# The end of the feed-forward block: squares on ScalarE, pair sums on GpSimd, the norm weight ahead of the root, square root with reciprocal, two output transfers

## The edit

The squares move from VectorE to ScalarE, with one instruction for each tile, and GpSimd adds them in pairs, so that TensorE sums four tiles and not eight. While this goes on, VectorE writes `h` times the norm weight into a new buffer `y_out`. ScalarE takes a square root in place of the logarithm and the exponential, and its table is loaded earlier, behind the copies out of PSUM. VectorE takes the reciprocal of the root and multiplies `y_out` by it in two instructions of four tiles each, and SyncE stores each half with one transfer.

```diff
-STORED = {"m": 16 * 2, "ssd": 16 * 3, "ml": 16 * 4, "y": 16 * (4 + KD)}
+HALVES = 2
+STORED = {"m": 16 * 2, "ssd": 16 * 3, "ml": 16 * 4, "y": 16 * (4 + HALVES)}
...
+        out = ctx.enter_context(nc.sbuf_tensor("y_out", [P, KD, OWN], F32))
...
+        def half_of(n):
+            return slice(n * KD // HALVES, (n + 1) * KD // HALVES)
...
-            for i in range(KD):
-                sp.wait_ge(y_ready, i + 1)
-                sp.dma_start(o["y"][:, i, :], h[:, i, OWN0:M]).then_inc(o["stored"], 16)
+            for n in range(HALVES):
+                sp.wait_ge(y_ready, n + 1)
+                sp.dma_start(o["y"][:, half_of(n), :], out[:, half_of(n), :]).then_inc(o["stored"], 16)
             sp.wait_ge(o["stored"], STORED["y"])
...
-            for i in range(KD):
-                pe.wait_ge(sq_ready, i + 1)
-                m = pe.matmul(ss[:, 0:OWN], const(k, "ones"), ssq[:, i, :], start=(i == 0), stop=(i == KD - 1))
+            for i in range(0, KD, 2):
+                pe.wait_ge(pair_ready, i // 2 + 1)
+                m = pe.matmul(ss[:, 0:OWN], const(k, "ones"), ssq[:, i, :], start=(i == 0), stop=(i == KD - 2))
             m.then_inc(ss_done, 1)
...
-            act.activation(spare[:, :], const(k, "eps"), ACT.Ln)
+            act.activation(spare[:, :], const(k, "eps"), ACT.Sqrt)
+            for i in range(KD):
+                act.wait_ge(h_ready, 2 * (i + 1))
+                act.activation(ssq[:, i, :], h[:, i, OWN0:M], ACT.Square).then_inc(sq_ready, 1)
             act.wait_ge(ss_done, 1)
-            act.activation(rstd_y[:, :], ss[:, 0:OWN], ACT.Ln, bias=const(k, "eps"), scale=1.0 / D).then_inc(log, 1)
-            act.wait_ge(log, 1)
-            act.activation(rstd_y[:, :], rstd_y[:, :], ACT.Exp, scale=-0.5).then_inc(rstd_ready, 1)
+            act.activation(rstd_y[:, :], ss[:, 0:OWN], ACT.Sqrt, bias=const(k, "eps"), scale=1.0 / D
+                           ).then_inc(root_ready, 1)
...
                 for s, t in ((1, slice(0, OWN_L)), (0, slice(OWN_L, OWN))):
-                    link.put(dve.scalar_tensor_tensor(out=hq[:, t], in0=d[:, t], scalar=k["mod"][:, 40 + i, s:s + 1],
-                                                      in1=hq[:, t], op0=ALU.mult, op1=ALU.add))
-                link.sync()
-                dve.tensor_tensor(ssq[:, i, :], hq, hq, ALU.mult).then_inc(sq_ready, 1)
-            dve.wait_ge(rstd_ready, 1)
+                    dve.scalar_tensor_tensor(out=hq[:, t], in0=d[:, t], scalar=k["mod"][:, 40 + i, s:s + 1],
+                                             in1=hq[:, t], op0=ALU.mult, op1=ALU.add).then_inc(h_ready, 1)
+            dve.wait_ge(h_ready, 2 * KD)
             for i in range(KD):
-                hq = h[:, i, OWN0:M]
-                dve.scalar_tensor_tensor(out=hq, in0=hq, scalar=col(k, "final_norm", i), in1=rstd_y[:, :], op0=ALU.mult,
-                                         op1=ALU.mult).then_inc(y_ready, 1)
+                link.put(dve.tensor_scalar(out[:, i, :], h[:, i, OWN0:M], col(k, "final_norm", i), None, ALU.mult))
+            dve.wait_ge(root_ready, 1)
+            link(dve.reciprocal(rstd_y[:, :], rstd_y[:, :]))
+            for n in range(HALVES):
+                x = out[:, half_of(n), :]
+                dve.tensor_tensor(x, x, spread(rstd_y[:, :].unsqueeze(1), [P, KD // HALVES, OWN]),
+                                  ALU.mult).then_inc(y_ready, 1)
...
             pool.wait_ge(f_lo, FT)
+            for i in range(0, KD, 2):
+                pool.wait_ge(sq_ready, i + 2)
+                pool.tensor_tensor(ssq[:, i, :], ssq[:, i, :], ssq[:, i + 1, :], ALU.add).then_inc(pair_ready, 1)
```

More of the change, by code:

```diff
@@ L2966, in ffn @@
         d_in = open_sems(nc, *[f"u_d_in{i}" for i in range(DR)])
-        sq_ready, ss_done, log, rstd_ready, y_ready, v_half, d_out_a, d_out_v, turned = open_sems(
-            nc, *["n3_" + n for n in ("sq", "ss", "log", "rstd", "y", "v_half", "d_out_a", "d_out_v", "turned")])
+        sq_ready, ss_done, h_ready, root_ready, y_ready, v_half, d_out_a, d_out_v, turned = open_sems(
+            nc, *["n3_" + n for n in ("sq", "ss", "h", "root", "y", "v_half", "d_out_a", "d_out_v", "turned")])
+        pair_ready, = open_sems(nc, "n3_pair")
         block = ctx.enter_context(nc.Block(no_gpsimd_drain=True))
```

## What the kernel has to compute

```python
D_MODEL = 1024
EPS = 1e-6

def rmsnorm(x, w):
    xf = x.astype(jnp.float32)
    y = xf * lax.rsqrt(jnp.mean(xf * xf, axis=-1, keepdims=True) + EPS)
    return y.astype(x.dtype) * w

def trunk_layer(h, mod, lp, states, on_grid):
    ...
    u = rmsnorm(h, lp['norm_ffn']) * (1.0 + scale2) + shift2
    h = h + gate2 * conv_ffn(u, lp, on_grid)
    return h, new_states

# at the end, for context tokens and latent tokens alike
y = rmsnorm(h, final_norm)
```

## Where the time went without the edit

| what | before |
|---|---|
| median of 3 runs | 1038.84 us (1038.62 to 1053.94) |
| the profiled execution, its own time | 1035.18 us |
| its span, slowest core (core 2) | 1033.2 us |
| spans of the 8 cores | 1025.5 to 1033.2 us |
| granted clock, median of each die | 0.931 and 0.930 |
| VectorE takes the first tile of the down result (L3250) | from 1014.77 us |
| VectorE, the two updates of one tile together (L3250) | 0.49 us; every 0.75 us a tile |
| VectorE, the square of one tile (L3253) | 311 ns, the last from 1020.56 us |
| last turning product of TensorE (L3072) starts; the run of L3076 behind it | 1018.12 us; 1018.66 us |
| VectorE product of 128x512 in f32 (L2546) | 680 ns |
| 8 output transfers: packets, bytes | 1152 packets, 0.60 MB, all under 2 KB |
| DMA engines active for them | about 1026.0 to 1029.9 us |

### Profiler output for the unedited kernel

One profiled execution on the slowest core, in us unless ns is written; L12 is line 12 of the kernel. 1 busy time (PEld: TensorE's weight loads), 2 busy tenths in 40 slices (PEclk: granted clock), 3 DMA queues, 4 the chain that ended last, 5 costly groups with the idle time before them and its releaser, 6 DMA issues. The chain is left out here.

```text
span 1033.2 us, 14582 instructions; the slowest of 8 cores (1025.5 to 1033.2 us)
## 1 busy us (share of the span) xinstructions
PE 897.8 (87%) x5612; PEld 787.3 (76%) x5612; DVE 556.9 (54%) x951; ACT 436.1 (42%) x852; POOL 166.8 (16%) x195
## 2 busy tenths in 40 slices
PE   3689999988999999998758968786897968999995
PEld 1278999978989998887437857675797867898883
DVE  2534367673223340100447734597558579999983
ACT  4353332222136541211461327445654465656551
POOL 0300000000000320111512030101354301111110
PEclk9799999989999999999979788798898989999996
DMA  8743455454465679131972467302454246665610
GB/s 264 258 122 99 157 168 144 138 172 146 154 223 171 191 215 185 53 119 52 266 259 84 113 182 231 127 22 70 156 207 148 78 158 209 207 220 191 216 66 24
DMA packets 65893, 161.74 MB, mean 157 GB/s; under 512 B 6368, under 2 KB 31120, under 8 KB 64928
## 3 DMA queue, kind: packets, MB, share of 16 engines
q1 hardware_dynamic: 58000, 131.87, 41.8%
q0 software_dynamic: 7824, 28.94, 8.3%
HBM read 139.88 MB, written 20.91 MB: 156 GB/s over the span
## 5 line engine op out<-in xcount | busy, mean ns | idle before, releaser
L1083 DVE TENSOR_TENSOR wl<-raw,wh 128x1024 fp32r<-128x1024 f32 x46 | 56.3, 1225 | 162.5 <-ACT wh L967 162.4
L288 PE MATMUL acc<-uh,wh 128*128 128x402 f32 (+3 forms) x520 | 137.4, 329 | 2.7 <-issue 2.7
L288 PE MATMUL acc<-ul,wh 128*128 128x402 f32 (+3 forms) x520 | 135.2, 325 | 0.0
L288 PE MATMUL acc<-uh,wl 128*128 128x402 f32 (+3 forms) x520 | 135.1, 325 | 0.0
L288 PEld LDWEIGHTS acc<-uh,wh 128*128 128x128 f32 x520 | 96.9, 192 | 17.3 <-issue 17.0
L288 PEld LDWEIGHTS acc<-ul,wh 128*128 128x128 f32 x520 | 97.8, 191 | 0.0
L288 PEld LDWEIGHTS acc<-uh,wl 128*128 128x128 f32 x520 | 97.6, 191 | 0.0
L967 ACT ACTIVATE wh<-raw 128x1024 fp32r<-128x1024 f32 x46 | 48.6, 1059 | 102.0 <-DMA raw<-in_w_in_ch 96.3
L2799 PE MATMUL acc_o<-a_hi,wh_o 128*128 128x274 f32 x192 | 60.0, 312 | 12.5 <-DVE a_lo L2842 8.0
L3196 DVE SCALAR_TENSOR_TENSOR y<-gp,par,y 128x128 f32<-128x128 f32 (+1 forms) x176 | 64.9, 368 | 6.9 <-ACT gp L3108 1.4
L2799 PE MATMUL acc_o<-a_hi,wl_o 128*128 128x274 f32 x192 | 58.0, 302 | 0.0
(11 more groups left out here) (438 smaller groups left out, 2055.6 us busy)
## 6 DMA issues: line engine op xcount, KB each, us to landing
raw_u<-in_w_up SPq DMA_DIRECT2D x44, 512.0 KB, 5.1
raw<-in_w_in_ch SPq DMA_DIRECT2D x41, 512.0 KB, 6.3
raw<-in_w_ada SPq DMA_DIRECT2D x38, 512.0 KB, 6.7
raw<-in_w_o SPq DMA_DIRECT2D x24, 512.0 KB, 3.6
raw_d<-in_w_down SPq DMA_DIRECT2D x22, 512.0 KB, 5.3
mix_raw<-in_w_in_ch POOLq DMA_DIRECT2D x12, 512.0 KB, 4.2
scr_xbc<-branch POOLq DMA_DIRECT2D x10, 576.0 KB, 7.9
raw<-scr_xbc SPq DMA_DIRECT2D x9, 640.0 KB, 9.2
```

The source lines that it names most:

```text
L288: ins = pe.matmul(acc[:, bank, 0:n], w, act[:, kt, t0:t0 + n], start=(kt == 0 and s), stop=(last_k and e))
L1083: dve.tensor_tensor(lo, w, hi.bitcast(F32), ALU.subtract).then_inc(lo_done, 1)
```

## Measured

The edit saved 0.66% of the run time.

The changed kernel takes 1031.47 us (median of 6 runs, 1029.96 to 1034.16), beside 1038.73 us for the kernel before (6 runs). The ratio is 0.9934, with a 95% interval of 0.9915 to 0.9953, so 4.9 to 8.8 us less.

A forecast was written before the change was run, and what follows sets the result against it. The last 20 us were taken as a chain paced by TensorE, where every link counts; stores ending 1.8 to 2.9 us earlier gave 2.4 us off 1038.84, so 1036.4 us, range 1033.8 to 1038.9.

The forecast's parts named there:

- TensorE's sums set the pace, not the squares: End chain: channel sums behind the turning products set the pace; one sum left ends at 1021.7, not 1022.9, 1.2 us won.
- Table load and exponential out, reciprocal in: Behind the sum: table load (1.28 us) and exponential (0.33 us) leave the path, a reciprocal of about 1.06 us enters.
- The speed of the stores: Final output: two large stores at 180 to 260 GB/s end between 1027.0 and 1028.1, 1.8 to 2.9 us earlier.
- What follows the stores stays: End of the kernel: the time behind the stores was taken as unchanged, so no gain was forecast there.
- not all of the chain's gain need arrive: Last tile ready near 1024.8, not 1027.3; of these 2.5 us not all need reach the end, stores starting 0.7 us after 1024.0.
- The rival story: GpSimd's adds held up by VectorE, table load between square and root, large store gains nothing: 3 us lost, 1041.5; no chance given.

## Review

### Why the prediction was right in the chain and wrong in its size

The prediction forecast 2.4 us less; the median fell by 7.3 us. The tail, counted on each core from ScalarE's first copy of the last down product to the core's last instruction, became 5.85 us shorter in the mean of the eight cores. The direction was right, the size was not, and the miss lies in the stores: in their speed, and above all in the time behind their last packet, which the prediction left as it was.

**The main cause.** Two parts add up to the 5.85 us. The stores are the larger: with the kernel before storing four tiles at a time in two transfers (rows of 2336 bytes in each partition), and nothing else of the change, the tail fell from 21.25 to 18.14 us, 3.1 us. Behind stores of that kind the shorter chain brought the rest, from 18.14 to 15.40 us, 2.7 us. Taken in the other order, with the whole change but eight stores of one tile each (rows of 584 bytes), the chain brought 1.4 us and the stores 4.4; they are the larger part either way. By stretches, the first packet went out 1.5 us earlier, the packets took 1.7 us and not 4.0, and the core ended 0.85 us behind the last of them and not 2.9. What makes the stores good is the length of their rows: with the whole change in place and the same two transfers, but made of 584-byte rows in place of 2336-byte rows, the tail was 20.96 us in the mean (19.6 to 24.5), so that all but 0.3 us of the gain was gone, less than these tails spread. The number of transfers is not shown to matter: with 584-byte rows behind the new chain, two ended no earlier than eight (20.96 and 19.81 us).

**TensorE's sums set the pace, not the squares: right.** With the pair sums taken out, and the squares still on ScalarE, ScalarE started on the channel sum at 11.09 us of the tail, just as before the change. With pairs it starts at 9.70. The prediction said 1.2 us for this and it is 1.4. Two sizes in it were off and partly cancelled, which was luck: GpSimd's add of 146 columns was sized at about 0.8 us from one of 256 columns (905 ns) and took 0.44, and the last sum behind it was given 0.6 us and took 0.95 until the root began (1021.21 to 1022.16).

**Table load and exponential out, reciprocal in: right.** The reciprocal of 146 columns was estimated at 1.06 us and took 1.07. From the start of the root to the end of the last product the kernel before needed 4.39 us (1022.88 to 1027.27) and the changed one 2.95 (1022.16 to 1025.11). Together with the 1.4 us ahead of it the last product ends 2.8 us earlier; 2.5 had been forecast.

**The speed of the stores: wrong.** The prediction gave the new stores 180 to 260 GB/s, which is 2.3 to 3.3 us for 0.60 MB and lies in the range of the busier slices of the kernel before (up to 264). Those slices were no limit for wide rows: eight issues in 3.67 us fed 73 KB each 0.46 us, and in the first half of the transfer the engines were mostly idle between two of them. The two stores of 2336-byte rows took 1.67 to 1.77 us from their first packet to the end of their last, 339 to 359 GB/s, with up to 411 in a slice of 0.25 us. The Trainium skill, "DMA: Bandwidth & Descriptors", section "Specifications", has 435 GB/s as the ceiling of the fabric and about 358 GB/s as the limit of HBM for a core; the whole of this short store lies at the second of these, and single slices lie between the two.

**"What follows the stores stays": wrong, and the larger miss.** The prediction carried over, without a reason, what lay between the last packet and the end on one core, 3.3 us (1029.9 to 1033.2). Over all eight cores of the kernel before this was 1.9 to 3.9 us, mean 2.9; a cost that differs twofold between cores doing the same work is not fixed. With rows of 2336 bytes it was 0.83 to 0.86 us on every core, under the old chain and under the new one, and this alone is 2.0 of the 5.85 us. With two transfers of 584-byte rows it was 2.8 to 6.4 us. So the landing behind the last packet depends on the rows. SyncE's wait behind its last issue, which holds the rest of the packets too, says the same: 2.3 to 4.9 us before, 1.8 to 1.9 with long rows, 6.1 to 10.9 with two transfers of short ones. The Trainium skill, "Perfetto Trace Analysis", section "DMA Instruction — HWDGE (DVE, Sync)", says that the semaphore is raised only once the write ahead of it is confirmed, which "can cause a surprisingly long delay especially when the write target is HBM". The traces agree for short rows, where the cores of the kernel before ended 1.9 to 3.9 us after their last packet; with long rows they ended within 1 us of it.

**The savings of chain and stores depend on each other.** The prediction saw that not all of the chain's gain need arrive: it had the first packets go out 1.3 us earlier, at 1024.7, which is 12.9 us of the tail, and they did at 12.8. What it lacked is that the form of the stores decides how much of the gain arrives at the end. The new chain ends the last product 2.8 us earlier. With eight narrow stores it was worth 1.4 us: the eight issues, 0.46 us each, start only 1.5 us earlier and end 1.5 us earlier. With two stores of long rows it was worth 2.7, and the last issue ended 2.8 us earlier.

**The rival story**, that GpSimd is held up by VectorE and that ScalarE loads a table between square and root, did not come about: each add took 0.44 us, the last one with VectorE's weight products beside it, and there is no table load between them. Its time of 1041.5 us does not follow from its own 3 us either; 1038.84 and 3 make 1041.8.

**What stays open.** The median fell by 7.3 us and the tail by 5.85. The difference lies inside the interval (4.9 to 8.8 us), and the start of the tail, which differs by up to 9 us between the cores of one execution, moved by 0.2 us in the mean. Why short rows land late is also open. The run with two transfers of short rows has them short on the side of SBUF alone, where the pitch was padded, so that this side suffices; rows short on the side of the output alone were not tried. Nor was it tried whether the eight cores disturb each other in these writes, though the spread from core to core (waits of 6.1 to 10.9 us for the same work) would fit it.

### What to carry to other kernels

Here the last store was on the path with its issue, its transfer and its landing, and nothing hid it. Look for this at the end of other kernels. Read the landing wait on every core, and count the packets: if neighbouring tiles can be stored as one long row for each partition, try it: here the landing became quick and even. Two transfers in place of eight, with the rows left short, brought nothing. Never take the speed of an issue-paced store for that of the path, and size the gain of a shorter chain together with the stores behind it.

### What the runs showed of the hardware that was not expected

- 0.60 MB in two stores with 2336-byte rows landed 1.8 to 1.9 us after the last issue ended, on all 8 cores of three kernels. The same bytes in two stores with 584-byte rows took 6.1 to 10.9 us; on one core they moved up to 339 GB/s at first and under 125 GB/s later. Behind the last packet passed 0.83 to 0.86 us with the long rows and 2.8 to 6.4 us with the short ones.
- Eight stores of 73 KB, spaced 0.46 us apart by their issue, with the same 584-byte rows, landed 1.7 to 5.9 us after the last issue; between the last packet and the end of the core passed 1.3 to 5.4 us.
- GpSimd added two tiles of 128x146 in f32 in 0.44 us, the last time with VectorE's products beside it; one reciprocal of the same shape on VectorE took 1.07 us, 3.4 times the 0.31 us of VectorE's square of that shape before.
